# Expert-row ring: ten buffers at its opening, one query chunk loaded between the rows, the first rows reordered

**Profiler page.** One profiled execution on the slowest core, in us unless ns is written; L12 is line 12 of the kernel. 1 busy time (PEld: TensorE's weight loads), 2 busy tenths in 40 slices (PEclk: granted clock), 3 DMA queues, 4 the chain that ended last, 5 costly groups with the idle time before them and its releaser, 6 DMA issues.

```text
span 1267.6 us, 14101 instructions
## 1 busy us (share of the span) xinstructions
PE 1141.4 (90%) x4824; PEld 697.4 (55%) x4824; DVE 867.0 (68%) x2320; ACT 312.1 (25%) x1006; POOL 332.2 (26%) x285
## 2 busy tenths in 40 slices
PE   9999999989999999999999998989787877777776
PEld 6866658767856677786556554544232323322322
DVE  2758735566445777863887777777778777777655
ACT  0125300244111232321133222232222222222222
POOL 0000000000011000000434644545644545454430
PEclk9999999999999999999999999999988999999999
DMA  8751256833145566446799999999999999999995
GB/s 346 305 200 67 100 199 254 305 115 133 67 199 197 207 213 227 195 182 250 306 403 402 423 422 422 422 423 423 424 423 423 424 423 424 423 424 423 423 422 215
DMA packets 54166, 389.10 MB, mean 307 GB/s; under 512 B 8104, under 2 KB 9640, under 8 KB 14800
## 3 DMA queue, kind: packets, MB, share of 16 engines
q0 software_dynamic: 37792, 269.63, 51.6%
q1 hardware_dynamic: 16304, 118.59, 24.6%
HBM read 387.12 MB, written 1.07 MB: 306 GB/s over the span
## 4 chain that ended last, share of the span: by engine, by line
PE 48%; DMA 35%; DVE 12%; ACT 2%; issue 2%; POOL 0%; SPq 0%; DVEq 0%; ACTq 0%
PE bank L567 14%; PE bank L561 13%; DMA wring<-peer_uv_in,arena 12%; DMA arena<-peer_uv_in,arena 12%; PE bank L1153 9%; DMA hT<-peer_uv_in,arena 5%; DMA const<-peer_uv_in,arena 5%; PE bank L969 2%; PE bank L596 2%; DVE arena L1652 2%; PE bank L642 1%; DVE arena L1660 1%; DMA wring<-w_in 1%; PE bank L628 1%; PE bank L792 1%
## 5 line engine op out<-in xcount | busy, mean ns | idle before, releaser
L1153 PE MATMUL bank<-arena 128*128 128x512 f32 x416 | 204.1, 623 | 44.0 <-ACT arena L1616 42.8
L1153 PE MATMUL bank<-wring,arena 128*128 128x512 f32 x384 | 179.7, 602 | 38.2 <-ACT arena L1616 38.1
L567 PE MATMUL bank<-hT,wring 128*128 128x256 f32 (+1 forms) x896 | 172.5, 351 | 1.9 <-ACT arena L1400 1.0
L2476 POOL TENSOR_TENSOR small<-small,const 128x1 f32<-128x1 f32 (+3 forms) x18 | 16.1, 897 | 572.2 <-DVEq L1664 261.0
L567 PEld LDWEIGHTS bank<-hT,wring 128*128 128x128 f32 x896 | 150.3, 190 | 25.7 <-issue 8.7
L1153 PEld LDWEIGHTS bank<-arena 128*128 128x128 f32 x416 | 78.2, 197 | 154.3 <-issue 84.5
L2380 DVE CUSTOM_DVE_ANT_0 arena<-arena 128x1024 f32<-128x1024 f32 x104 | 127.0, 1223 | 52.3 <-DMA arena<-peer_uv_in,arena 51.2
L2515 POOL DMA_INDIRECT arena<-peer_uv_in,arena x103 | 126.0, 1223 | 131.3 <-PE bank L1153 114.5
L2380 DVE CUSTOM_DVE_ANT_0 wring<-wring,arena 128x1024 f32<-128x1024 f32 x96 | 117.2, 1222 | 49.4 <-DMA wring<-peer_uv_in,arena 49.0
L1153 PEld LDWEIGHTS bank<-wring,arena 128*128 128x128 f32 x384 | 69.3, 190 | 134.7 <-issue 70.3
L2515 POOL DMA_INDIRECT wring<-peer_uv_in,arena x93 | 114.9, 1236 | 103.0 <-PE bank L1153 91.1
(11 more groups left out here) (260 smaller groups left out, 1498.2 us busy)
## 6 DMA issues: line engine op xcount, KB each, us to landing
wring<-w_in SPq DMA_DIRECT2D x22, 2048.0 KB, 8.4
wring<-ada_in SPq DMA_DIRECT2D x12, 2048.0 KB, 8.8
wring<-wo_in SPq DMA_DIRECT2D x5, 2048.0 KB, 8.0
wring<-br_in SPq DMA_DIRECT2D x2, 2048.0 KB, 9.3
arena<-pq_in SPq DMA_DIRECT2D x3, 1024.0 KB, 14.2
wring<-w1b_in SPq DMA_DIRECT2D x2, 1120.0 KB, 8.7
const<-const_in SPq DMA_DIRECT2D x1, 2188.5 KB, 17.8
arena<-cmp_in SPq DMA_DIRECT2D x2, 1024.0 KB, 10.8
```

Of the source, the lines that this page charges most:

```text
L567: ins = pe.matmul(bank[:, at:at + n_tok], w[:, k, col:col + P], rhs[:, k, :], start=(k == 0), stop=(k == KC - 1))
L1153: ins = pe.matmul(sums_of[half][:, :], diag[:, at % NDIAG, :], v_row[slot_of[at]][:, half * 512:(half + 1) * 512], start=(n == 0), stop=(n ...
```

**Old kernel.**

| | before |
|---|---|
| median time, 3 runs | 1268.54 us |
| the profiled execution: time / span | 1269.45 / 1267.6 us |
| granted TensorE clock | 0.989 |
| busy: PE / DVE / ACT / POOL | 90% / 68% / 25% / 26% |
| moved by DMA | 389.10 MB, of it 269.63 MB by the gathers' queue |
| GB/s in the 40 slices, from slice 20 (about 602 us) on | 306 403 402 423 422 422 422 423 ... 423 422 215 |
| chain that ended last, by engine | PE 48%, DMA 35%, DVE 12%, ACT 2% |
| the same chain from 540 to 710 us | the first rows' DVE work from 612 to 638 us, PE without a gap from 638 to 707 us, waits for gathered rows after that |
| search for head 1 in that chain, two blocks of DVE work | 622.5 to 627.4 and 630.5 to 634.7 us |

**Task.**

```python
def block(xb):                                   # 128 tokens at a time
    q = (xb @ w_query).reshape(PEER_BLOCK, PEER_HEADS, 2, PEER_HALF)
    s = jnp.einsum('mhpd,hpnd->mhpn', q, sub_keys).astype(jnp.float32)
    s1, i1 = lax.top_k(s[:, :, 0], PEER_TOPK)
    s2, i2 = lax.top_k(s[:, :, 1], PEER_TOPK)
    cand = (s1[..., :, None] + s2[..., None, :]).reshape(PEER_BLOCK, PEER_HEADS, PEER_TOPK * PEER_TOPK)
    cidx = (i1[..., :, None] * PEER_N_KEYS + i2[..., None, :]).reshape(PEER_BLOCK, PEER_HEADS, PEER_TOPK * PEER_TOPK)
    top, pos = lax.top_k(cand, PEER_TOPK)
    idx = jnp.take_along_axis(cidx, pos, axis=-1)
    g = jax.nn.softmax(top, axis=-1)
    act = jax.nn.gelu(jnp.einsum('mhkd,md->mhk', expert_u[idx], xb).astype(jnp.float32))
    w = (g * act).astype(xb.dtype)
    return jnp.einsum('mhk,mhkd->md', w, expert_v[idx])
```

**Modification.**

- Output rows: `out_rows(1, 1)` follows `out_rows(0, 1)` on PE at once, ahead of row 0; before, it came after row 1. DVE takes up its result after row 3 (before: row 7).
- Head 1's queries come after row 3 on PE (before: ahead of row 0), its key scores after row 5; its search is one block of DVE work after row 9 (before: half after row 3, half after row 5).
- Query chunk 3 (2 MB) is loaded into the place of chunk 0 when chunk 0's last query is done (after row 35). Before, it was loaded in two halves into buffers 5 and 17 ahead of the rows. Chunks 2 and 3 change places in the second half of the plan.
- The ring opens with ten buffers: 17 and 5 are there from the start (17 until row 70), 6 and 16 are listed for rows 8 and 9. Buffers 1 and 2 open at row 112 (before: row 37).
- The merged tokens (`mrgT`) lie at the end of the arena, in one tile for both token halves; one small DVE step (`branch_a(2)`) comes a little earlier.

```diff
+        place[("pq", 0, 3)] = (IN_ARENA, 1)
...
-        mrg_of = [arena[:, (9 + t) * D:(10 + t) * D].rearrange("p (k s) -> p k s", k=KC) for t in range(TT)]
+        mrgT = arena[:, ARENA - 2 * D:ARENA].rearrange("p (k s) -> p k s", k=KC)
...
-        SCORE_SLOT, QUERY_SLOT, GATES_SLOT, ONCE = 17, 4, 3, 18
+        LAST_EARLY, QUERY_SLOT, GATES_SLOT, ONCE = 17, 4, 3, 18
-        freed_by = {n: ("wo2", 1, 1) for n in slots_in(("wo2", 0, 1))}
+        freed_by = {n: ("wo2", 1, 1) for n in [5] + slots_in(("wo2", 0, 1))}
...
-        freed_by.update({n: ("pq", c, 3, 1) for c in range(4) for n in slots_in(("pq", 0, c))})
+        freed_by.update({n: ("pq", c, 3, 1) for c in (1, 2, 3) for n in slots_in(("pq", 0, c))})
...
-        new_slots = {0: [ONCE, 0, BRANCH_SLOT, GATES_SLOT] + slots_in(("wo2", 0, 0)), 8: slots_in(("wo2", 0, 1)),
-                     37: slots_in(("pq", 0, 0)), 78: slots_in(("pq", 0, 1)), 95: [5], 112: slots_in(("pq", 0, 2)), 122: [13, 14, 15]}
+        new_slots = {0: [LAST_EARLY, ONCE, 0, BRANCH_SLOT, GATES_SLOT] + slots_in(("wo2", 0, 0)) + [5] + slots_in(("wo2", 0, 1)),
+                     78: slots_in(("pq", 0, 1)), 95: slots_in(("pq", 0, 2)), 112: slots_in(("pq", 0, 3)), 122: [13, 14, 15]}
...
+            if n == 70:
+                last_score = last_user.pop(LAST_EARLY)
...
-        plan = [(1, ("hs", 1)), (1, ("out",)), (5, ("q", 1, 0, 0)), (7, ("q", 1, 1, 0)), (9, ("hs", 2))]
-        plan += [(11, ("q", 1, 2, 0)), (13, ("q", 1, 3, 0)), (15, ("pT", 1)), (17, ("hs", 3))]
-        plan += [(row, ("q", 2, n, 0)) for n, row in enumerate((19, 23, 27, 31))] + [(33, ("ps", 0, 2))]
-        plan += [(row, ("q", 0, n, 1)) for n, row in enumerate((17, 21, 25, 29))]
-        plan += [(row, ("q", 3, n, 0)) for n, row in enumerate((37, 41, 45, 49))] + [(51, ("ps", 0, 3))]
+        plan = [(3, ("head1",)), (5, ("hs", 1)), (5, ("q", 1, 0, 0)), (7, ("q", 1, 1, 0)), (9, ("hs", 2))]
+        plan += [(13, ("q", 1, 2, 0)), (15, ("pT", 1)), (17, ("q", 1, 3, 0)), (19, ("hs", 3))]
+        plan += [(row, ("q", 2, n, 0)) for n, row in enumerate((21, 25, 29, 31))] + [(33, ("ps", 0, 2))]
+        plan += [(row, ("q", 0, n, 1)) for n, row in enumerate((23, 27, 33, 35))]
+        plan += [(row, ("q", 3, n, 0)) for n, row in enumerate((45, 47, 49, 51))] + [(53, ("ps", 0, 3))]
...
-            choice_at.setdefault(3 if n < 8 else 5, []).append((1, n))
+            choice_at.setdefault(9, []).append((1, n))
...
             out_rows(0, 1)
-            head_queries(1)
+            out_rows(1, 1)
...
-                            if piece[0] == "out":
-                                out_rows(1, 1)
+                            if piece[0] == "head1":
+                                head_queries(1)
...
-                    for part, n in enumerate(slots_in(("pq", 0, 3))):
-                        if part:
-                            full(sp, ("mT", 1))
-                        sp.dma_start(pair[n], a["pq"][3][:, part * 2 * D:(part + 1) * 2 * D]).then_inc(sem(f"in_pq3_{part}"), 16)
...
+                elif chunk == ("pq", 0, 3):
+                    full(sp, chunk_last[("pq", 0, 0)])
...
-                    if i in (4, 5):
+                    if i in (4, 5, 6):
                         branch_a(i - 4)
...
-                    if at > 5:
+                    if at > 9:
                         for which, part in due:
                             choose(which, part)
                         due = []
...
-                    if at == 7:
+                    if at == 3:
                         out_rows(1, 1)
```

More of the change, by code:

```diff
@@ L212, in program @@
             place[("cmp", layer, 0)] = (IN_YT, layer)
-        loads = chunks[:-2] + [("wo2", 0, 1), ("pq", 0, 0), ("pq", 0, 1), ("pq", 0, 2)]
+        loads = chunks[:-2] + [("wo2", 0, 1), ("pq", 0, 0), ("pq", 0, 1), ("pq", 0, 2), ("pq", 0, 3)]
         loads.insert(loads.index(("wo", 1, 0)), ("w2", 0, 2))
@@ L367, in slots_in @@
         def slots_in(chunk):
-            p = place.get(chunk, (None,))[0]
+            p = place[chunk][0]
             if chunk == ("pq", 0, 2):
                 return [7 + 2 * p, QUERY_SLOT]
-            if chunk == ("pq", 0, 3):
-                return [5, SCORE_SLOT]
             return {IN_CONST: [6, 16], IN_ARENA: [1, 2]}.get(p, [7 + 2 * p, 8 + 2 * p])
-        SCORE_SLOT, QUERY_SLOT, GATES_SLOT, ONCE = 17, 4, 3, 18
+        LAST_EARLY, QUERY_SLOT, GATES_SLOT, ONCE = 17, 4, 3, 18
         BRANCH_SLOT = 8 + 2 * place[("br", 0, 1)][0]
-        freed_by = {n: ("wo2", 1, 1) for n in slots_in(("wo2", 0, 1))}
+        freed_by = {n: ("wo2", 1, 1) for n in [5] + slots_in(("wo2", 0, 1))}
         freed_by.update({n: ("wo2", 0, 1) for n in slots_in(("wo2", 0, 0))})
-        freed_by.update({n: ("pq", c, 3, 1) for c in range(4) for n in slots_in(("pq", 0, c))})
+        freed_by.update({n: ("pq", c, 3, 1) for c in (1, 2, 3) for n in slots_in(("pq", 0, c))})
         freed_by.update({n: ("ps", 1, 3) for n in (13, 14, 15)})
         freed_by.update({n: ("bm", 1, 1) for n in (0, BRANCH_SLOT)})
-        new_slots = {0: [ONCE, 0, BRANCH_SLOT, GATES_SLOT] + slots_in(("wo2", 0, 0)), 8: slots_in(("wo2", 0, 1)),
-                     37: slots_in(("pq", 0, 0)), 78: slots_in(("pq", 0, 1)), 95: [5], 112: slots_in(("pq", 0, 2)), 122: [13, 14, 15]}
+        new_slots = {0: [LAST_EARLY, ONCE, 0, BRANCH_SLOT, GATES_SLOT] + slots_in(("wo2", 0, 0)) + [5] + slots_in(("wo2", 0, 1)),
+                     78: slots_in(("pq", 0, 1)), 95: slots_in(("pq", 0, 2)), 112: slots_in(("pq", 0, 3)), 122: [13, 14, 15]}
         slot_of, use_no, last_user, fresh = [], [], {}, []
@@ L400, in program @@
         pieces = {}
-        plan = [(1, ("hs", 1)), (1, ("out",)), (5, ("q", 1, 0, 0)), (7, ("q", 1, 1, 0)), (9, ("hs", 2))]
-        plan += [(11, ("q", 1, 2, 0)), (13, ("q", 1, 3, 0)), (15, ("pT", 1)), (17, ("hs", 3))]
-        plan += [(row, ("q", 2, n, 0)) for n, row in enumerate((19, 23, 27, 31))] + [(33, ("ps", 0, 2))]
-        plan += [(row, ("q", 0, n, 1)) for n, row in enumerate((17, 21, 25, 29))]
-        plan += [(row, ("q", 3, n, 0)) for n, row in enumerate((37, 41, 45, 49))] + [(51, ("ps", 0, 3))]
+        plan = [(3, ("head1",)), (5, ("hs", 1)), (5, ("q", 1, 0, 0)), (7, ("q", 1, 1, 0)), (9, ("hs", 2))]
[3 more added lines that the diff above has]
+        plan += [(row, ("q", 3, n, 0)) for n, row in enumerate((45, 47, 49, 51))] + [(53, ("ps", 0, 3))]
         plan += [(row, ("q", 1, n, 1)) for n, row in enumerate((53, 57, 61, 65))]
-        plan += [(row, ("q", 3, n, 1)) for n, row in enumerate((67, 71, 75, 79))]
+        plan += [(row, ("q", 2, n, 1)) for n, row in enumerate((67, 71, 75, 79))]
         plan += [(83, ("h2", 1, 0)), (85, ("ps", 1, 0)), (87, ("ps", 1, 1))]
-        plan += [(row, ("q", 2, n, 1)) for n, row in enumerate((89, 91, 93, 95))]
+        plan += [(row, ("q", 3, n, 1)) for n, row in enumerate((89, 91, 93, 95))]
         plan += [(99, ("ps", 1, 2)), (103, ("ps", 1, 3))]
@@ L1048, in out_rows @@
                         pe.wait_ge(sem("mrg"), 2 * t + k // 4 + 1)
-                    ins = pe.matmul(bank[:, :], mrg_of[t][:, k, :], w[:, k, :], start=(k == 0), stop=(k == KC - 1))
+                    ins = pe.matmul(bank[:, :], mrgT[:, k, t * P:(t + 1) * P], w[:, k, :], start=(k == 0), stop=(k == KC - 1))
                 finish(ins, ("wo2", half, t))
@@ L1106, in queries @@
                         taken(pe, ("pT", 1, half))
-                if c >= 2:
+                if c == 2:
                     if (b, t) == (0, 0):
                         for part in range(2):
-                            pe.wait_ge(sem(f"in_pq{c}_{part}"), 16)
-                    low, high = [pair[n].rearrange("p (k c) -> p k c", k=4) for n in slots_in(("pq", 0, c))]
+                            pe.wait_ge(sem(f"in_pq2_{part}"), 16)
+                    low, high = [pair[n].rearrange("p (k c) -> p k c", k=4) for n in slots_in(("pq", 0, 2))]
                     bank = job(("pq", c, b, t))
@@ L1616, in _ @@
                     act.activation(diag[:, (at + r) % NDIAG, :], ident, ACT.Copy, scale=wcur[:, w:w + 1]).then_inc(sem("diag_ready"), 1)
-                if at == 0:
+                if at == 4:
+                    x1_squares(1)
+                if at == 6:
                     head_queries(1)
+                if at == 8:
                     head_scores(1)
-                if at == 6:
-                    x1_squares(1)
                 for piece in filler(g - 1) if g else []:
-                    if piece[0] == "out" or piece == ("hs", 1):
+                    if piece[0] == "head1" or piece == ("hs", 1):
                         continue
@@ L1634, in _ @@
                     else:
+                        if piece == ("ps", 1, 0):
+                            act.wait_ge(sem("row_used"), last_score + 1)
                         key_scores(*piece[1:])
@@ L2162, in branch_a @@
                 g = gates_t[:, 8 * half + 4:8 * half + 8, t * P:(t + 1) * P]
```

(5 more changed lines are left out.)

**Forecast.** From about 604 us the bytes the gathers still move, at 422 to 423 GB/s, set the time. 1268.5 - 6 (idle time returned) + 5 (chunk 3's bytes) = 1267.5 us, range 1263.5 to 1271.5 us.

**Outcome.** Change in run time: +0.28%.

The changed kernel takes 1270.99 us (median of 12 runs, 1268.60 to 1272.95), the kernel before, run beside it, 1267.26 us (1265.43 to 1269.45). The ratio is 1.0028, interval 1.0019 to 1.0037: slower by about 3.5 us (0.0028 x 1267.3). The time lies in the forecast range, but on the other side of the kernel before: about 1 us faster was forecast.

A forecast was written before the change was run, and what follows sets the result against it.

The forecast's parts named there:

- "slower": Whole kernel: slower than the kernel before by over 0.2%, chance 0.22; faster had 0.34, within 0.2% had 0.44.
- The limit: From about 604 us: only DMA idle time after the first gather and bytes added there move the end; 422 to 423 GB/s.
- The bytes: Chunk 3's load, moved into the saturated stretch: 2.1 MB / 423 GB/s = 5.0 us, all on the path.
- The ten buffers: Rows 7 to 9: issued when the output rows end, about 620 us, before row 6 lands at about 623 us.
- The step that failed: Head 1's search, about 9 us: row 16's index at about 645 us, engines dry at about 646; perhaps 0.5 us lost.
- The gain of the ring: Idle DMA time after the first gather: about 8 us can be had, 6 us of it expected back.
- My slower case: DVE's search block makes row 16 some 4 us late, ring follows DVE until row 30; gain eaten, bytes stay: 1272 us.

**Why the prediction was wrong.**

The main cause of the measured outcome, 3.5 us slower where about 1 us faster was forecast: the change put 2 MB more into a stretch in which the DMA engines were already full, and what it gave back ahead of that, it mostly lost again in one new hole of 5.4 us, in which the gathers wait for the search of head 1. With the 2 MB taken out the kernel was 3.9 us faster, with the search moved ahead 2.8 us, and with both 7.1 us. That the time still fell into the forecast range says little: the range was 8 us wide, and "slower" had the lowest of the three chances, 0.22.

- **The limit was read rightly.** I had written that from the first gather on only two things move the end, the bytes and the idle time of the DMA engines. Between 605 and 735 us they were idle for about 9.0 us before and 6.9 us after, measured against 423 GB/s. Over the same 131.2 us from the first gather of each execution it is 10.2 and 8.7 us (390 and 395 GB/s), so 1.5 us was returned, where I had forecast 6. From 735 us to the end both traces run at 411 GB/s, so the parts of the change that act later show no cost. The sum -1.5 + 5.0 = 3.5 us meets the 3.3 us between the traces from the first gather on and the 3.5 us of the ratio.

- **The bytes were sized rightly.** I put 5.0 us for chunk 3's load among the rows. With that load cut to 16 KB the kernel was 3.9 us faster (ratio to the kernel before 0.9997 instead of 1.0028), and its trace 4.6 us shorter from the first gather on. About 1 us of the 5.0 lay over idle time that shows up without the load, from 720 to 730 us (366 GB/s instead of 409); the measured 3.9 us, uncertain by 1.7, agrees with either number.

- **The ten buffers work.** They were to let row 8 go out without the wait of 5.84 us for the output rows. Row 8 was issued 1.35 us after row 7 instead of 7.81 us, and the rate from 625 to 630 us rose from 165 to 426 GB/s. From 605 to 630 us about 4 us came back (405 GB/s on the mean instead of 336).

- **The step that failed** was "row 16's index comes at about 645 us, when the engines run dry at about 646 us: perhaps 0.5 us lost". Row 16 is the first gather of head 1, and its index is the last result of head 1's search on DVE. The loss was 5.4 us. Seen microsecond by microsecond (windows view of the changed kernel: us, busy time of PE, weight loads, DVE, ACT and POOL, granted clock, DMA share, GB/s):

```profile
644.00:645.00 1.00, 1.00 (x5) 0.52 (x4) 0.90 (x5) 0.26 (x2) 0.00 (x0) 1.00 1.03 434
645.00:646.00 1.00, 0.40 (x4) 0.21 (x2) 0.97 (x4) 0.00 (x0) 0.00 (x0) 1.00 0.36 148
646.00:647.00 1.00, 0.00 (x0) 0.00 (x0) 0.97 (x4) 0.00 (x0) 0.00 (x0) 1.00 0.10 41
647.00:648.00 1.00, 0.00 (x0) 0.00 (x0) 0.96 (x3) 0.00 (x0) 0.36 (x1) 1.00 0.00 0
648.00:649.00 1.00, 0.00 (x0) 0.00 (x0) 1.00 (x3) 0.00 (x0) 1.00 (x1) 0.54 0.00 0
649.00:650.00 1.00, 0.00 (x0) 0.00 (x0) 0.89 (x4) 0.20 (x1) 0.69 (x2) 0.50 0.00 0
650.00:651.00 1.00, 0.00 (x0) 0.00 (x0) 0.73 (x3) 0.65 (x3) 0.69 (x2) 0.50 0.91 131
```

  The engines ran dry at about 645.4 us, roughly half a microsecond sooner than I had it. The index came at 647.2 us instead of 645: the search was as long as I took it (8.8 us), but began at 638.4 instead of 635.6 us, because ACT, which has the copy of a query block ahead of them in its program, stood 4.71 us before that block, which PE was still computing, and held back the weights of rows 8 and 9 and head 1's key scores behind it. That is read from the trace; no run moved this copy alone. And I let the data flow from the moment the index was there: the gather was issued at 647.64 us, its issue took 1.68 us, and nothing moved before 650.0 us, some 3 us after the index. So of the 5.4 us, 1.8 went by before the index, 2.8 from there to the first byte, and 0.8 at a low rate after that. By the same numbers an index at 645.0 us would still have left a hole of about 3 us (an estimate: 2.8 + 0.8 us, less the 0.4 us for which the engines still had work): the time from index to data is the larger part of what the step left out. The Trainium skill (DMA: Bandwidth & Descriptors, "Latency and other measured facts") gives about 1 us to the first byte of a DMA issued from GpSimd; the trace agrees, with 0.7 us, only if that is counted from the end of the issue at 649.3 us.

- **The hole is one of the two causes, and it can be filled.** With head 1's queries ahead of row 0, its search after rows 5 and 7 and a root step on POOL moved from row 14 to row 18, the index came at 640.8 us, the engines stayed at 419 to 428 GB/s from 640 to 655 us, and the kernel was 2.8 us faster than the changed one (ratio 1.0006, uncertain by 1.7 us). With the load cut to 16 KB as well the ratio was 0.9972, 7.1 us under the changed kernel: within their uncertainty the two terms add. In the trace with the search moved alone, some 2.2 of the 5.4 us turned into smaller losses elsewhere: about 1 us behind one slow issue of row 7, which the kernel with both edits does not have, and 1.1 us from 655 to 680 us.

- **The gain of the ring was set too high as well.** I expected 6 of 8 us back. Without the added bytes and without the late index it was 3.5 us (2.0 to 5.2). What stays then is a wait for PE: from 645 to 665 us the gathers wait for PE to free buffers, at 329 to 395 GB/s, in part of that time with PE at the lower of its clocks. My slower case, a late row 16 with the ring at DVE's pace until row 30 and 1272 us, was right in its first half; I gave it too little weight. The hole was 5.4 us instead of 4, but the ring did not follow DVE after it: it was back at 423 to 428 GB/s from 655 to 680 us. So its 1272 us, near the 1271 measured, is in part luck.

**What to carry to other kernels.**

Where a queue of transfers is already saturated, a load moved into that stretch costs most of its bytes (here 3.9 of 5.0 us); a buffer won that way has to return more than that. Deeper buffering covers late buffers only: the next address has to be known early enough too, and work that was postponed to let the first transfers through may be the work that computes it. When such a deadline is worked out, walk through the program order of every engine on its path, and count the time from index to flowing data, here 3 us.

**What the runs showed of the hardware that I had not expected.**

PE ran out of work at 645.4 us, when DVE was in the search. Its granted clock was still 1.00 until 648 us, 0.54 in the next microsecond and 0.50 from 649 to 654 us, the lower of its two levels (1.2 instead of 2.4 GHz). The matmuls of the first two rows after the hole ran into it (PE's timeline of the changed kernel, rows 0 and 1 and then rows 10 and 11):

```profile
618.94 3.60 PE L1154 MATMUL bank<-arena 128*128 128x512 f32 x8
...
651.01 5.62 PE L1154 MATMUL bank<-arena 128*128 128x512 f32 x8 [5.61 <-ACT arena L1615]
```

That is 2.0 us more for the same eight matmuls. The Trainium skill (TensorE: Matmul & The Clock Gate, "What's actually happening") names the same two levels, the lower one for an idle engine, and the trace agrees. In the transfers those 2 us do not show: the gathers moved at 410 to 434 GB/s from 652 to 658 us while PE was slow or caught up. With the search early and the load cut to 16 KB it was otherwise. PE stood idle for 1.96 us before rows 8 and 9, the clock was 0.64 from 643 us and 0.50 from 644 to 646 us, their matmuls took 5.40 us, and the issue of row 18 waited 2.43 us for PE. With the search early alone PE stood idle for 1.95 us at the same place, the clock stayed at 1.00, the matmuls took 3.70 us, and the same issue waited 1.19 us.
